# The Fourier mix's bias rows: one broadcast store in the stage before, or eight stores from 128 partitions inside the stage; and VectorE's folds one chunk further ahead

## The edit

MixIn loses its `rows` step: the product, the copy, the store and the PSUM bank. In Fourier, VectorE first copies `rb` 128-fold along the free axis (33 x 8 x 128). Behind the channel tables, TensorE makes for each of the 8 heads a 128 x 512 product whose 128 rows are all the head's row; ScalarE copies each to one of four tiles; SP stores each, 256 KB from 128 partitions, to `s_bias[h]`. These stand ahead of the folds on TensorE and ScalarE, and on SP between the loads of chunks 1 and 2. From the fifth row on, ScalarE's copy waits for the store four rows earlier. SP's load of the bias stretches moves behind the loads of all chunks and the landing of all eight stores; POOL's loads wait for the folds of chunks 0 and 1. VectorE's own order becomes fold 0, fold 1, fold 2, sums 0, fold 3, sums 1, sums 2, sums 3; the order on TensorE and ScalarE is as before.

```diff
@@ MixIn.walk (and with it the rows step of every engine)
-            if t == NT // 2:
-                yield "rows", 0
...
@@ FourierTables
-    def pe_rows(self, w, bank):
-
-        w.wait_ge(self.loaded, 14)
-        w.e.matmul(bank[0:NH2, :], self.rb, self.hot, start=True, stop=True).then_inc(self.rows_prod.h, 1)
-
-    def dve_rows(self, w, bank):
-        w.wait_ge(self.rows_prod, 1)
-        w.e.tensor_copy(self.hot[0:NH2, :], bank[0:NH2, :]).then_inc(self.rows_out.h, 1)
-
-    def sp_rows(self, w):
-        w.wait_ge(self.rows_out, 1)
-        w.e.dma_start(self.core.s_bias, self.hot[0:NH2, :].unsqueeze(1).broadcast_to([NH2, P, 4 * P])).then_inc(self.rows_st.h, 16)
@@ Fourier.__init__
+        self.rb = sb("w_rb_all", [N_BUCKETS + 1, NH2, P])
+        self.rows = [sb(f"w_row{i}", [P, 4 * P]) for i in range(4)]
...
+        for h in range(NH2):
+            self.use["row", h] = len(self.free)
+            n_act += 1
+            self.free.append(("act", n_act))
...
@@ Fourier.pe, behind the channel tables
+        w.wait_ge(self.rb_out, 1)
+        for h in range(NH2):
+            bank = self.pe_bank(w, "row", h)
+            w.e.matmul(bank[:, :], self.rb[:, h, :], t.hot, start=True, stop=True).then_inc(self.row_prod.h, 1)
@@ Fourier.act, behind the channel tables
+        for h in range(NH2):
+            w.wait_ge(self.row_prod, h + 1)
+            w.wait_ge(self.row_st[h % 4], h // 4)
+            w.e.activation(self.rows[h % 4][:, :], self.banks[self.use["row", h] % 8][:, :], ACT.Copy).then_inc(self.act_out.h, 1)
@@ Fourier.dve
-        for kind, c in self.walk():
-            if kind == "fold":
-                self.dve_fold(w, c)
-            else:
-                self.dve_transform(w, c)
+        w.e.tensor_copy(self.rb[:, :, :], self.t.rb.unsqueeze(2).broadcast_to([N_BUCKETS + 1, NH2, P])).then_inc(self.rb_out.h, 1)
+        self.dve_fold(w, 0)
+        self.dve_fold(w, 1)
+        for c in range(self.NCH):
+
+            if c + 2 < self.NCH:
+                self.dve_fold(w, c + 2)
+            self.dve_transform(w, c)
@@ Fourier.pool
+        w.wait_ge(self.folded, 2)
         self.windows.pool_load(w)
@@ Fourier.sp
         self.sp_u(w, 0)
         self.sp_u(w, 1)
-        self.windows.sp_load(w)
+        for h in range(NH2):
+            w.wait_ge(self.act_out, 2 + h + 1)
+            w.e.dma_start(self.core.s_bias[h], self.rows[h % 4][:, :]).then_inc(self.row_st[h % 4].h, 16)
         for c in range(2, self.NCH):
             self.sp_u(w, c)
+        for st in self.row_st:
+            w.wait_ge(st, st.count)
+        self.windows.sp_load(w)
```

More of the change, by code:

```diff
@@ L1444, in __init__ @@
                     self.free.append(("qn", t + 1))
-            elif kind == "rows":
-                self.use["rows", t] = len(self.free)
-                self.free.append(("rows", 1))
             elif kind == "u":
@@ L1494, in pe @@
                 self.pe_to_h(w, t)
-            elif kind == "rows":
-                self.tables.pe_rows(w, self.pe_bank(w, "rows", t))
             elif kind == "qkv":
@@ L1507, in pe_bank @@
             kind, n = self.free[i - 6]
-            w.wait_ge({"qn": self.qn_out, "u": self.u_out, "scaled": self.scaled, "rows": self.tables.rows_out}[kind], n)
+            w.wait_ge({"qn": self.qn_out, "u": self.u_out, "scaled": self.scaled}[kind], n)
             if kind == "qn":
@@ L1639, in dve @@
                 self.dve_to_h(w, t)
-            elif kind == "rows":
-                self.tables.dve_rows(w, self.banks[self.use["rows", t] % 6])
             elif kind == "qkv":
@@ L1721, in sp @@
                     self.tables.sp_load(w)
-            elif kind == "rows":
-                self.tables.sp_rows(w)
             elif kind == "qkv":
@@ L1770, in signals @@
         self.clear, self.loaded = s.take("f_clear", 2), s.dma("f_tables_in", 14)
-        self.rows_prod, self.rows_out, self.rows_st = s.take("rows_product", 1), s.take("rows_out", 1), s.dma("rows_stored", 1)
     def dve_clear(self, w, split, n):
@@ L1911, in __init__ @@
                 self.dve_at[c] = n_dve
+        self.rb_out, self.row_prod = s.take("rb_all_out", 1), s.take("row_product", NH2)
+        self.row_st = [s.dma(f"row{i}_stored", NH2 // 4) for i in range(4)]
         self.u_in = [s.dma(f"f_u{i}_in", NCH // 2) for i in range(2)]
```

## The computation

```
proj = h @ w_in                      # u_f (512 wide), q (512), k (128), v (128)
# Fourier mix, 8 groups of 64 channels, per group:
mixed = fft2(u_f over (tokens, channels), "ortho").real
y_f   = mixed @ w_fourier[group] + b_fourier[group]
# windowed attention, 8 heads, blocks of 128 queries against 384 keys:
bias  = rel_bias[bucket(key - query)]          # 32 buckets, one column per head
p     = softmax(q k^T / 8 + bias, and a sink per head), masked beyond 128 positions
out   = concat(y_f, p @ v) @ w_out
```

## Baseline

| | us |
|---|---|
| median of 3 runs (3625.68 to 3633.86) | 3630.4 |
| the profiled execution | 3624.57 |
| its span in the trace | 3622.8 |

### Profiler output for the unedited kernel

One profiled execution on the slowest core, in us unless ns is written; L12 is line 12 of the kernel. 1 busy time (PEld: TensorE's weight loads), 2 busy tenths in 40 slices (PEclk: granted clock), 3 DMA queues, 4 the chain that ended last, 5 costly groups with the idle time before them and its releaser, 6 DMA issues. The chain is left out here.

```text
span 3622.8 us, 55365 instructions
## 1 busy us (share of the span) xinstructions
PE 3288.5 (91%) x21574; PEld 2771.6 (77%) x21575; DVE 1800.6 (50%) x4063; ACT 1328.8 (37%) x2927; POOL 988.0 (27%) x997
## 2 busy tenths in 40 slices
PE   6999999898999979789878999937999999999997
PEld 5777777676777758688755677727999999999997
DVE  3332232312888868532225952256555555655553
ACT  4111421113888832243314842213333433333341
POOL 3246422562122104333201224411122122112221
PEclk9999999998999989899899999958999999999999
DMA  5324422343444356433230122215666666666663
GB/s 164 88 79 152 145 79 67 122 137 120 148 130 130 94 211 243 157 110 74 58 107 28 49 83 104 105 67 174 207 212 209 209 209 211 209 206 214 209 209 94
DMA packets 430571, 509.30 MB, mean 141 GB/s; under 512 B 32740, under 2 KB 355140, under 8 KB 428390
## 3 DMA queue, kind: packets, MB, share of 16 engines
q1 hardware_dynamic: 411254, 452.00, 38.9%
q0 software_dynamic: 12928, 52.43, 5.5%
q10 hardware_dynamic: 6128, 1.32, 0.2%
HBM read 404.39 MB, written 101.28 MB: 140 GB/s over the span
## 5 line engine op out<-in xcount | busy, mean ns | idle before, releaser
L171 PE MATMUL bank<-w_hi,hT_hi 128*128 128x512 f32 x768 | 313.0, 408 | 0.3 <-POOL hT_lo L645 0.3
L172 PE MATMUL bank<-w_lo,hT_hi 128*128 128x512 f32 x768 | 305.1, 397 | 0.0
L173 PE MATMUL bank<-w_hi,hT_lo 128*128 128x512 f32 x768 | 305.0, 397 | 0.0
L1010 ACT ACTIVATE probs<-scores,rows 128x256 f32<-128x256 f32 (+1 forms) x576 | 258.8, 451 | 71.2 <-DVE rows L1051 68.3
L2710 ACT ACTIVATE e_sil<-bank 128x256 f32<-128x256 f32 x128 | 49.1, 383 | 493.1 <-PE bank L173 493.1
L1051 DVE CUSTOM_DVE_ANT_0 scores<-bank,band 128x256 f32<-128x256 f32 (+1 forms) x576 | 177.0, 363 | 61.9 <-PE bank L949 61.5
L2757 DVE TENSOR_TENSOR e_hid<-e_sil,bank 128x256 f32<-128x256 f32 x128 | 53.4, 417 | 266.4 <-ACT e_sil L2710 266.4
L2930 POOL DMA_INDIRECT out<-e_y,idx x32 | 51.1, 1596 | 472.6 <-DVE e_y L2895 467.7
L171 PEld LDWEIGHTS bank<-w_hi,hT_hi 128*128 128x128 f32 x768 | 146.5, 191 | 38.1 <-issue 7.2
L173 PEld LDWEIGHTS bank<-w_hi,hT_lo 128*128 128x128 f32 x768 | 145.9, 190 | 34.4
L172 PEld LDWEIGHTS bank<-w_lo,hT_hi 128*128 128x128 f32 x768 | 146.4, 191 | 30.8
(11 more groups left out here) (360 smaller groups left out, 10294.0 us busy)
## 6 DMA issues: line engine op xcount, KB each, us to landing
e_raw<-in_w_gate SPq DMA_DIRECT2D x64, 1024.0 KB, 5.2
e_raw<-in_w_up SPq DMA_DIRECT2D x64, 1024.0 KB, 5.8
e_raw<-in_w_down SPq DMA_DIRECT2D x64, 1024.0 KB, 5.3
w_raw<-in_w_in SPq DMA_DIRECT2D x48, 512.0 KB, 4.2
w_ada<-in_w_ada SPq DMA_DIRECT2D x48, 512.0 KB
s_o<-rows SPq DMA_DIRECT2D x288, 66.0 KB, 1.9
o_in<-s_o SPq DMA_DIRECT2D x48, 396.0 KB, 4.4
s_qkT<-qkT SPq DMA_DIRECT2D x48, 256.0 KB, 2.3
```

The source lines that it names most:

```text
L171: pe.matmul(out, left.hi, right.hi, start=start, stop=False)
L172: pe.matmul(out, left.hi, right.lo, start=False, stop=False)
L173: return pe.matmul(out, left.lo, right.hi, start=False, stop=stop)
L1010: end = w.e.activation(pr[:, h, lo:], sc[:, h, lo:], ACT.Exp, bias=row[:, P + h:P + h + 1], scale=-1.0, accum_out=row[:, P + 2 + h:P + 3 + h])
```

## A guess before measuring

The prediction took TensorE (PE), busy 91% of the span, as the bound, with stalls in MixIn and Fourier. Savings 23.4 + 0.5 + 16.8 = 40.7 us took 3630.4 to 3589.7, rounded to 3590; range 3579 to 3605.

## Measured

Change in run time: -0.84%.

The changed kernel takes 3601.6 us (median of 5 runs, 3593.5 to 3608.4) against 3633.2 (5 runs of the kernel before, beside it): a ratio of 0.9916, 95% interval 0.9896 to 0.9936, or 31.6 us less. That is inside the range (3579 to 3605) and on the forecast side, but 9 us short of the 40.7 us of the sum, and the time lies above the forecast's own range (3582 to 3596). The times of one kernel differ by more than these 9 us from run to run: the code ahead of MixIn is the same in all kernels of this study, and yet MixIn's first product starts between 1531.7 and 1541.7 us in their profiles (1531.74 before, 1539.20 after).

What follows compares the result with a forecast made beforehand.

Steps and rivals of the forecast that it cites:

- Part 1: MixIn without the rows step: saves 1.14 us of product and the 22.28 us stall, 23.4 us in all.
- Rival D: MixIn's stall is not caused by the broadcast store; only 18.4 us saved, 3612 us; chance 0.04.
- the share of 0.48: DMA engines' busy share while MixIn's old broadcast store runs at 55 GB/s, read as about 8 of 16 engines.
- Part 2: Eight bias rows at Fourier's start take the place of a wait and a cold fold: 0.5 us gained.
- rival B: Late rows in Fourier: stores hang behind loads, ScalarE holds fold copies, or half-clock rows; costs 2 to 8 us; chance 0.13.
- C: Rival: Fourier's row stores go at the broadcast's 55 GB/s, 4.8 us each; saving 22 us, 3608 us; chance 0.07.
- E: Rival: slower than before, chunk 2's load so late that Fourier loses more than MixIn gains; 3632 or more; chance 0.03.
- Part 3: VectorE folds chunks 2 and 3 ahead in Fourier, removing pauses and cold folds: 8.4 us each, 16.8 us gained.

Runs made afterwards that it cites:

- store16: Kernel before, with each head's row made on two partitions (16 instead of 8) for the same 2 MB broadcast store; 23.8 us less than before, ratio 0.9934.
- mixin128: Kernel before, with bias rows made on 128 partitions and stored by one DMA in MixIn, plus the changed kernel's fold and load order; 38.1 us less than before.
- folds_only: Kernel before with only VectorE's new fold order, the rows step staying in MixIn; 18.6 us less than the kernel before.
- rows_only: Changed kernel with VectorE's old fold order, the bias rows staying in Fourier; 13.9 us less than the kernel before.
- rows_late: Changed kernel with the eight 33-partition row products moved behind fold 1 on TensorE and ScalarE; 28.3 us less than the kernel before.

## Afterwards

### Why the prediction was right, and where its sum was off

**Part 1** held: MixIn is 24.7 us shorter, where 23.4 was forecast, the long beat and its wait are gone, and store16 shows the cause, the broadcast from 8 partitions. Rival D falls. The 1.3 us more lie in the first tiles, ahead of where the row step stood (50.4 us to the first transposes of q before, 49.1 after), where the kernels of the study differ by up to 3 us, so they are not the change's. The prediction took the share of 0.48 for 8 of 16 engines, which agrees with 0.94 from 16 partitions; that this is what made the store slow is not shown (see mixin128).

**Part 2** is the term that was mis-sized. "I take 7.4, since the granted clock had risen at the end of the tables and PE would now run on" failed: PE ran on, but the clock had not risen in the tables (0.50 to their end) and did not rise in the row products. The upper price of that paragraph, 14.8 us at half clock and 6.9 lost, is near what came: 14.02 us, and transform 0 at 30.2 us instead of 22.0, 8.2 lost where 0.5 gained was put into the sum. Some 6.6 of these 8.7 us are the row products; 2.1 are fold 0, which was to cost what fold 1 costs, 4.07 us, but began cold and took 6.1. The two price rows at hand were both at full clock; the row that the prediction lacked is one of a run of products on few partitions. The Trainium skill, TensorE: Matmul & The Clock Gate, Part 1 (What's actually happening), says that the clock follows how busy PE has been. The trace disagrees as to busy time: 4.00 of 4.00 us busy at 0.50, on 33 partitions, against full clock from the fourth pass on for the same products on 128. The rest of Part 2 held: VectorE's copy took 0.68 us and cost nothing, the stores landed in 2.0 us, chunk 2's load was in time (VectorE folded it at 1840.51, waiting only for PE, 13 us ahead of the sums). In the forecast's terms rival B came true by its second half, the rows at the half clock; its first half, and C and E, did not.

**Part 3** held in its mechanism and, taken alone, in its size: 16.9 us in folds_only, with the `mid` wait at 0.89 (0.7 forecast). In the changed kernel it gave 13.5, because the clock fell once in each of transforms 1 and 2, 1.70 us each. The statement "granted clock 1.00 from fold 1 to the end" was wrong, and no term and no rival had a price for such a fall. One reading beside it was off without weight in the sum: a granted clock of 0.63 means that about three quarters of fold 2, not half, ran at 1.2 GHz.

So the miss of the sum is 8.7 us in Part 2 and 3.3 in Part 3, less 1.3 gained in Part 1: 10.7, and 40.7 - 10.7 = 30.0 is what the stages show; the medians show 31.6.

The measured 3601.6 us lies above the forecast's own range and also above rival B's 3592 to 3598, since the losses of Part 2 and Part 3 came together. That it still lies within 3579 to 3605 is in part luck: the upper end left some room above B, but not for this reason.

### What to carry to other kernels

Price a broadcast store by the partitions that it reads from, and try more of them before moving it anywhere; here 16 instead of 8, by one wider product, one small copy and one changed view of the DMA, brought 24 us of the change's 32, and 128 brought MixIn no more. Price TensorE work that is to fill a wait at both clock levels, above all if it takes few partitions; then try to fill the spare ones with zeros, which kept the clock up here and cost VectorE 0.91 us inside a wait. An engine whose next work is ready but stands behind a wait in program order can take it first, if the buffers of both are free; that was worth 16.9 us for a changed order of calls.

### What was not expected of the hardware

With PE busy without a gap, products on 33 partitions stayed at a granted clock of 0.50 throughout (14.0 us for 16 passes of 512 columns), or saw it fall from 1.00 after a few us (rows_only, rows_late); with zero rows filled up to 128 it rose within them and stayed up (8.2 us). A stretch of 2.1 us of one-column products was followed by a fall to 0.50 in transforms 1 and 2 of four of five kernels with the new order, in none of the other transforms, and in none of two kernels where it was divided; what decides it stays open. And the rate of a broadcast from SBUF grew with the partitions it reads even where the DMA engines were busy all the time already: 55 GB/s from 8, 100 from 16, 407 from 128.
